# Where the feed-forward weights of a hybrid decoder layer are cast to bfloat16

## The diff under test

The DRAM to DRAM casts are gone with `pool_ff`, its semaphores and the separate branch for feed-forward tiles. These tiles now take the path of the others: at the first use, in chunk 0's y, POOL casts them into their slot and SP copies the slot to WBF; from chunk 1 on they are loaded from WBF.

```diff
     def ring_take(name, k, sem, value):
...
         elif name in ("k", "v"):
             tiles.append((W32[name][k], "cast", None, (S[sem], value)))
-        elif name.startswith("ff"):
-            tiles.append((WBF[name][k], "ff", ff_tiles.index((name, k)), (S[sem], value)))
         elif (name, k) in kept:
             tiles.append((WBF[name][k], kept[name, k], None, (S[sem], value)))
         else:
...
     def pool_top_up():
         upto = min(used[fills["step"]["pool"]] + 4, len(tiles))
         fills["step"]["pool"] += 1
-        pool_ff()
         while fills["pool"] < upto:
...
-    def pool_ff():
-        n = fills["step"]["pool"] - 13
-        if n % 3 == 0 and 0 <= n // 3 < 16:
-            i = n // 3
-            name, k = ff_tiles[i]
-            if i >= 2:
-                POOL.wait_ge(S[f"ff_cast{i % 2}"], 16 * (i // 2))
-            POOL.dma_start(out=WBF[name][k], in_=W32[name][k]).then_inc(S[f"ff_cast{i % 2}"], 16)
...
             if kind != "cast":
-                if kind == "ff":
-                    if ("ff", keep) not in seen:
-                        SP.wait_ge(S[f"ff_cast{keep % 2}"], 16 * (keep // 2 + 1))
-                    seen.add(("ff", keep))
-                elif kind not in ("b", "c") and kind not in seen:
+                if kind not in ("b", "c") and kind not in seen:
                     SP.wait_ge(S[f"keep{kind % 4}"], 16 * kept_before[kind + 1][kind % 4])
```

More of the change, by code:

```diff
@@ L318, in build_program @@
     kept = {}
-    ff_tiles = [(name, k) for name in ("ff1a", "ff2a", "ff1b", "ff2b") for k in range(4)]
     landed = []
@@ L329, in landing @@
         landed.append((S[which], 16 * loads[which]))
[L331 to L335, removed]
     def ring_take(name, k, sem, value):
```

## What the kernel has to compute

```
h = layer_norm(x);  z = h @ W_in                      # 1024 -> 512 + 512 + 512
y_s5  = S5 states (diagonal, scanned over time) of z[:512], GELU, GLU
y_lru = conv(4) -> RG-LRU scan of z[512:1024], times GELU(z[1024:])
h = LN(alpha*h + [rms(y_s5); rms(y_lru)] @ W_mix)
h = LN(alpha*h + CrossAttn(h, LN(mem)))               # W_q, W_k, W_v, W_o, 256 memory tokens
h = LN(alpha*h + relu(h @ W_ff1)^2 @ W_ff2)           # 1024 -> 4096 -> 1024
```

## Where the time went without the edit

| | |
|---|---|
| median of 3 runs | 2244.89 us (2240.46 to 2487.45) |
| the profiled execution | 2242.5 us, span 2241.4 us on core 2 |
| spans of the 8 cores | 2222.7 to 2241.4 us |
| TensorE busy | 1772.2 us (79%) |
| VectorE, ScalarE, GpSimd busy | 1391.0, 1097.1, 401.7 us |
| DMA queue q1 (SP) | 335.53 MB, 43.9% of 16 engines |
| DMA queue q0 (POOL) | 39.60 MB, 12.0% of 16 engines |

### Its profile

One profiled execution on the slowest core, in us unless ns is written; L12 is line 12 of the kernel. 1 busy time (PEld: TensorE's weight loads), 2 busy tenths in 40 slices (PEclk: granted clock), 3 DMA queues, 4 the chain that ended last, 5 costly groups with the idle time before them and its releaser, 6 DMA issues.

```text
span 2241.4 us, 29940 instructions; the slowest of 8 cores (2222.7 to 2241.4 us)
## 1 busy us (share of the span) xinstructions
PE 1772.2 (79%) x9378; PEld 845.2 (38%) x9548; DVE 1391.0 (62%) x2214; ACT 1097.1 (49%) x1742; POOL 401.7 (18%) x487
## 2 busy tenths in 40 slices
PE   0651616556999999898999899989998989899895
PEld 0350202222444434443444344434443444344342
DVE  7632604467587747785678568856875688454623
ACT  1621604374457535754575457645764576344412
POOL 4110201211221122111311131103110411020100
PEclk9955757778999999999999999999999999999998
DMA  7498897853553566455654655465547553542441
GB/s 139 137 126 165 117 151 171 242 154 113 194 196 138 188 204 212 149 186 174 210 184 168 201 198 171 155 217 194 182 151 225 195 182 135 185 150 76 160 178 57
DMA packets 84201, 377.05 MB, mean 168 GB/s; under 512 B 23120, under 2 KB 23376, under 8 KB 52176
## 3 DMA queue, kind: packets, MB, share of 16 engines
q1 hardware_dynamic: 72928, 335.53, 43.9%
q0 software_dynamic: 11120, 39.60, 12.0%
HBM read 345.67 MB, written 68.16 MB: 185 GB/s over the span
## 4 chain that ended last, share of the span: by engine, by line
PE 58%; DMA 11%; DVE 11%; ACT 7%; issue 6%; POOL 3%; another core or an unknown queue 2%; SPq 2%; DVEq 0%; ACTq 0%; POOLq 0%
PE bank L435 32%; PE bank L655 15%; DMA R<-sc_z 4%; DMA outT<-R 3%; DVE R L873 2%; PE bank L366 2%; DMA bf_mix<-ring 2%; POOL UG L1561 1%; ACT R L1253 1%; DMA UG<-U 1%; PE bank L484 1%; SPq L1665 1%; PE bank L406 1%; PE bank L362 1%
## 5 line engine op out<-in xcount | busy, mean ns | idle before, releaser
L435 PE MATMUL bank<-h2b,ring 128*128 128x512 bf16 x1995 | 457.6, 385 | 40.6 <-ACT rl L1467 30.1
L655 PE MATMUL bank<-ffb,ring 128*128 128x512 bf16 x1995 | 455.5, 382 | 9.1 <-DVE ffb L1126 6.3
L1572 POOL TENSOR_SCALAR R<-R,vecs 128x512 f32<-128x512 f32 x192 | 222.8, 1173 | 996.4 <-ACT h2b L1253 487.4
L435 PEld LDWEIGHTS bank<-h2b,ring 128*128 128x128 bf16 x2048 | 200.6, 99 | 284.7 <-issue 58.1
L655 PEld LDWEIGHTS bank<-ffb,ring 128*128 128x128 bf16 x2048 | 201.2, 99 | 249.9 <-issue 14.7
L1126 DVE TENSOR_TENSOR ffb<-rl 128x512 bf16<-128x512 f32 x256 | 172.5, 692 | 146.0 <-ACT rl L1467 144.6
L435 PE MATMUL bank<-ba,ring 128*128 128x512 bf16 x1000 | 228.4, 382 | 13.1 <-ACT ba L1253 9.0
L1467 ACT ACTIVATE rl<-bank 128x512 f32<-128x512 f32 x256 | 147.9, 595 | 159.7 <-PE bank L435 143.3
L435 PE MATMUL bank<-hb,ring 128*128 128x512 bf16 x752 | 173.2, 384 | 21.5 <-ACT hb L1253 10.3
L1065 DVE SCALAR_TENSOR_TENSOR R<-R,bank 128x512 f32<-128x512 f32 x128 | 85.8, 684 | 154.7 <-POOL R L1572 79.5
L1403 ACT ACTIVATE bb<-R 128x1024 bf16<-128x1024 f32 x64 | 67.4, 1054 | 200.0 <-DVE R L1065 200.0
(11 more groups left out here) (248 smaller groups left out, 2740.2 us busy)
## 6 DMA issues: line engine op xcount, KB each, us to landing
ring<-bf_ff1a SPq DMA_DIRECT2D x32, 1024.0 KB, 6.0
ring<-bf_ff2a SPq DMA_DIRECT2D x32, 1024.0 KB, 6.9
ring<-bf_ff1b SPq DMA_DIRECT2D x32, 1024.0 KB, 5.2
ring<-bf_ff2b SPq DMA_DIRECT2D x32, 1024.0 KB, 6.8
ring<-sc_c SPq DMA_DIRECT2D x28, 896.0 KB, 5.0
ring<-bf_in SPq DMA_DIRECT2D x21, 1024.0 KB, 6.8
xt<-xT SPq DMA_DIRECT2D x8, 2048.0 KB, 9.8
sc_z<-xt SPq DMA_DIRECT2D x8, 2048.0 KB, 11.8
```

The lines of the kernel that those rows point to most:

```text
L435: ins = PE.matmul(b[:], w[:, m % 4, kt, :], rhs(kt), start=kt == 0, stop=kt == 7)
L655: ins = PE.matmul(b[:], w[:, m % 2, kt, :], ffb[:, kt, :], start=kt == 0, stop=kt == 15)
L1572: POOL.tensor_scalar(out=r[:, kt, :], in0=r[:, kt, :], scalar1=vc(gname, kt), scalar2=vc(bname, kt), op0=ALU.mult, op1=ALU.add).then_inc(S ...
```

## Forecast, written ahead of the run

Before 430 us DMA queues crowded by feed-forward casts were taken to bound the kernel, from 540 us TensorE. Gains of 99 less costs of 28 gave net 71 us: 2171.5 profiled, 2174 us median, range 2130 to 2228.

## Timing with the edit

New time over old: 0.9757, so faster.

The changed kernel takes 2189.35 us (median of four), the kernel before 2243.89: a ratio of 0.9757, 95% interval [0.9716, 0.9798]. The profiled execution went from 2242.5 to 2194.05 us. Some runs of a kernel fall in a slower state of the chip (2487.45 us for the kernel before) and no ratio counts them, so a ratio can differ a little from that of two medians.

What follows compares the result with a forecast made beforehand.

Steps and rivals of the forecast that it cites:

- The early gains: Before 430 us, shorter waits for memt, xt and bf_mix<-ring: 36 + 41 + 22 = 99 us (60 to 109).
- the step from bf_mix<-ring to the cast of w_q: Third early place, on POOL: 14 us in place of 36, a gain of 22 us (15 to 26).
- the first gain: VectorE's wait for memt behind SP's small copies: memt at about 172.7 us instead of 208.6, gain 36 us (20 to 40).
- A cast into the ring is cheaper than one into DRAM: DMA engine time of casts on q0: 5.2 us per MB into the ring against 8.7 into DRAM.
- Landing and lateness: Feed-forward ring tiles: casts land in 13 us; 2 us on each of six short leads, 12 us (0 to 60).
- The rival in which the casts do not hide: Feed-forward ring tiles: casts land in 27.8 us, each late tile is paid in full, 2346 us; chance 0.11.
- the sentence on the copies: SP's copies to DRAM: loads behind a landing cast wait anyway for later matmuls, in all but one or two places; cost nothing.
- 180 of 220 us, it fits: DMA room from 540 to 760 us: 114 us busy plus 66 for about twelve tiles' casts and copies, without much room.
- The shuffle: UG<-U behind casts on POOL, ahead of the GLU matmuls: 6 us in the first period, 7 (4 to 25) in the second.
- The clock: TensorE's matmuls run slower after a stall, 1.7 us each; two such stalls, 3 us.
- the stretch that was to grow by 20 to 25 us: Sign of being right: the 220 us after TensorE's first feed-forward matmul grow by 20 to 25 us.
- The second gate: Early stretch: SP's order around the keys and values store, or slow 64-byte runs, leaves gains of 50; 2223 us, chance 0.20.

Runs made afterwards that it cites:

- the later casts: The kernel before, with its DRAM to DRAM casts starting twelve steps later on POOL: 2232.77 us, 0.9958 of the kernel before.
- first use alone with its orders mended: Changed kernel with two ring casts held until UG<-U is issued and the last three ff1a copies issued before SP's wait for xt: 2160.85 us, 0.9651.

## Review

### Why the prediction was right or wrong

**The early gains** hold, place by place: 36, 41 and 22 us were worked out, 35, 41 and 19 measured. xt landed in 13.5 us where 10 to 13 were named, and the step from bf_mix<-ring to the cast of w_q took 18 us, not 14. The mechanism is shown twice, by the changed kernel's own rows and by the later casts, where the first gain appears alone and is paid back.

**A cast into the ring is cheaper than one into DRAM**: q0 takes 10.2% of 2193.0 us, 224 us of all engines, for the same 39.60 MB that took 12.0% of 2241.4, 269 us. That is 2.8 us less for each of 16 tiles; 8.7 less 5.2 was 3.5.

**Landing and lateness**: 13 us were taken; the medians are 8.6, 12.5, 11.4 and 14.1. Late tiles cost 7.3 us where 12 were allowed for. The rival in which the casts do not hide is out. The Trainium skill, "SBUF — State Buffer", section "SBUF: two separate sides", gives 3100 ns in place of 620 for a GpSimd DMA held up by VectorE, by which the prediction estimated 30 us. The trace shows no such price: POOL issued the feed-forward casts of this stretch in 0.53 to 0.61 us each while VectorE was busy for 155 of 259 us, and the waits for late tiles come to a quarter of that estimate.

**Where the step failed** is the sentence on the copies, "nothing, as long as landings stay under the lead". They cost 17 us by the kernel without them. Its condition did not hold: at the start of the feed-forward two copies landed in 22.9 and 16.1 us, and SP, which may not load a slot before its copy has landed, held R<-sc_z back by 7 us, and later sc_c. The prediction names this wait of a slot for its copy, but it priced only SP's waits for casts; those may cost little, as the copies issued by ScalarE, which took them away, brought no gain. It also left out what the copies' traffic, 3 MB beside xt at one moment, does to a load beside it: R<-sc_z took 14.8 us for 10.3. The residual (8.25 us against 0.60 and 1.78 before) and the state matmuls (6.4 us) paid for both. The sum "180 of 220 us, it fits" was an average, and 78% measured is near its 82%; the waits come from the pile at one place.

**The shuffle** was named as the next thing to be late and put at 7 us (4 to 25); it was 13.3 (13.71 less 0.44). The term was mis-sized: both casts ahead of it were issued together at 618 us, and the shuffle had to let both pass. In period 1 the 6 us for it came out at 11.1 against 4.9 us of waiting, 6.2.

**The clock** was given two short stalls and 3 us; it took 9, by TensorE's busy time in the stage (214.6 us against 205.6 without casts). There were three waits of over 6 us in the stage, and slow matmuls behind them (16 in 4.73 us at 645.20, where 3.61 is usual). Named waits of 7.3 + 13.3 + 5.9 + 6.4 = 33 us and these 9 make up the 42.

Together: costs of 28 us were forecast and some 47 came; gains of 99 us were forecast and 95 came. So the profiled execution took 2194 us where 2171.5 was worked out, and the median is 2189 us where 2174 was forecast. The way of the change and three quarters of its size came as forecast (some 54 us of 71); the stretch that was to grow by 20 to 25 us grew by 42. The second gate, the rival at 2223 us, did not appear at the places it named.

### What to carry to other kernels

When work leaves a stretch where queues are full, price each transfer that stood behind it from its landing in a calm stretch; that carried here. Then price the new place by what lies beside it at its worst moment and by what stands behind it in the same queue, not by the stretch's average share: two shuffles moved ahead of casts on POOL were worth 16 us. A copy that saves the prepared tile is not free although nobody computes with it: it holds its slot until it lands, and an engine that issues in order holds all that stands behind. And a preparation that nobody waits for can be split: the tiles with short leads prepared early in the quiet gaps, the others at their first use, came out best (0.9613), by little against first use alone with its orders mended (0.9651).

### What the runs showed of the hardware

Casts from DRAM to DRAM beside copies of many 64-byte runs slow those out of proportion: 3,584 runs took 40 us beside them and 3.5 us without, while the casts held 88% of the engines' time. The Trainium skill, "DMA: Bandwidth & Descriptors", section "Queues, rings and completion order", says that each DMA engine takes its queues in turn, a packet from each. By that a queue of tiny packets waits a large packet for each of its own; the two timings agree, and no run here shows the turns themselves.

Sixteen copies of 1 MB from DRAM to DRAM on SP's queue, beside ring casts, cost 0.011 of the time more than the same bytes from SBUF (0.9912 against 0.9802).

A copy from SBUF to DRAM is dear at a crowded moment: of the changed kernel's copies the four of ff1a landed in 21.7 us in the median and the four of ff2b in 9.2.
